# A cap of four blocks under way, and four address layouts, for the last 96 weight blocks of a DMA-fed decoder block

**Trace summary.** The page is one execution under the profiler, slowest core; times in us unless marked ns, Lnnn a source line. Parts: engine busy times, 40 slices in busy tenths (PEclk is TensorE's granted clock), DMA queues, the critical chain, the costliest instruction groups (busy, mean ns, idle before and its releaser), DMA issues.

```text
span 497.3 us, 7308 instructions; the slowest of 8 cores (494.1 to 497.3 us)
## 1 busy us (share of the span) xinstructions
PE 460.6 (93%) x3058; PEld 277.6 (56%) x3058; DVE 149.1 (30%) x231; ACT 146.5 (29%) x244; POOL 30.1 (6%) x37
## 2 busy tenths in 40 slices
PE   0999998899999998999999979999999999999664
PEld 0756572573555554777665528888888333334212
DVE  3645624753331327333231471000000111010012
ACT  5433619413320342233221252333423100001013
POOL 5401200071000000000000000000000000000000
PEclk9999999899999999999999999999999999999999
DMA  8999999999999999999999999999999999999992
GB/s 229 332 332 331 324 334 331 329 320 335 334 314 322 343 339 317 306 341 343 301 335 334 339 298 346 334 330 316 337 337 311 324 344 341 304 336 341 321 320 86
DMA packets 44504, 159.01 MB, mean 320 GB/s; under 512 B 5252, under 2 KB 5510, under 8 KB 44472
## 3 DMA queue, kind: packets, MB, share of 16 engines
q1 hardware_dynamic: 44312, 158.34, 97.3%
q10 hardware_dynamic: 160, 0.21, 0.1%
HBM read 157.99 MB, written 0.54 MB: 319 GB/s over the span
## 4 chain that ended last, share of the span: by engine, by line
PE 79%; DMA 9%; DVE 6%; ACT 3%; issue 2%; SPq 0%; DVEq 0%; ACTq 0%
PE bank L839 30%; PE bank L829 12%; PE bank L830 12%; PE bank L831 11%; DMA raw<-in_w_stream 8%; PE bank L976 6%; PE bank L920 2%; PE bank L1010 2%; DMA cols_sb<-in_cols 1%; DVE slot L1344 1%; PE bank L983 1%; DVE slot L1338 1%; ACT slot L1151 1%; ACT k_swap L1243 1%; PE bank L1040 1%
## 5 line engine op out<-in xcount | busy, mean ns | idle before, releaser
L839 PE MATMUL bank<-raw,h 128*64 128x512 f32 x256 | 117.3, 597 | 0.0
L840 PE MATMUL bank<-raw,h 128*64 128x512 f32 x256 | 117.3, 597 | 0.0
L829 PE MATMUL bank<-slot,slot 128*128 128x512 f32 x128 | 52.9, 413 | 14.4 <-DVE slot L1344 14.4
L839 PEld LDWEIGHTS bank<-raw,h 128*64 128x64 f32 x256 | 32.2, 137 | 59.1 <-issue 58.8
L1338 DVE SCALAR_TENSOR_TENSOR slot<-raw,cols_sb,slot 128x512 fp32r<-128x512 f32 x48 | 36.0, 792 | 59.0 <-ACT slot L1146 58.9
L830 PE MATMUL bank<-slot,slot 128*128 128x512 f32 x128 | 51.2, 400 | 0.0
L831 PE MATMUL bank<-slot,slot 128*128 128x512 f32 x128 | 51.0, 398 | 0.0
L1146 ACT ACTIVATE slot<-raw,cols_sb 128x512 fp32r<-128x512 f32 x48 | 32.0, 715 | 57.6 <-PE bank L831 52.6
L1344 DVE TENSOR_TENSOR slot<-raw,slot 128x1024 fp32r<-128x1024 f32 x24 | 31.2, 1299 | 57.8 <-ACT slot L1151 57.2
L829 PEld LDWEIGHTS bank<-slot,slot 128*128 128x128 f32 x128 | 24.8, 194 | 29.9 <-issue 22.5
L839 PE MATMUL bank<-raw,x_f 128*64 128x256 f32 (+1 forms) x96 | 32.5, 461 | 8.7 <-DMA raw<-in_w_stream 8.3
(11 more groups left out here) (171 smaller groups left out, 602.5 us busy)
## 6 DMA issues: line engine op xcount, KB each, us to landing
raw<-in_w_stream SPq DMA_DIRECT2D x291, 512.0 KB, 18.9
raw<-in_x_t SPq DMA_DIRECT2D x8, 512.0 KB, 14.1
raw<-in_w_stream SPq DMA_DIRECT2D x2, 256.0 KB, 16.8
out<-ple SPq DMA_DIRECT2D x1, 320.0 KB, 2.5
turn_sb<-in_c_turn SPq DMA_DIRECT2D x2, 128.0 KB, 15.6
table<-bias_row SPq DMA_DIRECT2D x8, 32.0 KB, 11.7
out<-ple ACTq DMA_DIRECT2D x1, 192.0 KB, 2.7
onehot<-in_c_onehot SPq DMA_DIRECT2D x1, 66.0 KB
```

The lines of the kernel that those rows point to most:

```text
L829: pe.matmul(acc, st_hi, mv_hi, start=first, stop=False)
L839: pe.matmul(acc[0:OWN, :], st, left, start=first, stop=last)
L840: return pe.matmul(acc[OWN:P, :], st, right, start=first, stop=last)
```

**Starting point.**

- time, median of 3: 499.16 us
- profiled execution, its own time: 499.37 us
- span of its slowest core: 497.3 us (cores: 494.1 to 497.3)
- PE busy: 460.6 us, 93%
- DVE, ACT, POOL busy: 149.1, 146.5, 30.1 us
- DMA queue of the blocks, share of 16 engines: 97.3%
- HBM read: 157.99 MB, 319 GB/s over the span with the writes

**Computes.**

```python
def reference(x, p, g_mix, w_in, w_a, w_b, w_out, g_ple, w_ple_gate, w_ple_proj, rel_bias, g_final):
    h = rms_norm(x, g_mix[0])
    q_a, k_a, v_a, z_a, q_b, k_b, v_b, z_b, g_a, g_b = split(h @ w_in[0])        # w_in: 2048 x 12288
    y_a = moba_attention(q_a, k_a, v_a, rel_bias) * silu(z_a)                    # 8 heads x 128
    y_b = retention(q_b, k_b, v_b) * silu(z_b)                                   # 8 heads x 128
    merged = sigmoid(g_a) * (y_a @ w_a[0]) + sigmoid(g_b) * (y_b @ w_b[0])       # w_a, w_b: 1024 x 2048
    x = x + merged @ w_out[0]                                                    # 2048 x 2048
    hp = rms_norm(x, g_ple[0])
    x = x + sigmoid(hp @ w_ple_gate[0]) * (p[0] @ w_ple_proj[0])                 # 2048 x 2048, 256 x 2048
    return rms_norm(x, g_final)
```

**Modification.** The last 96 blocks move to a second tensor, `w_late`, with four layouts of 24 blocks each. A block is read there as 32 groups of 4 rows of 4 KB. In the first layout groups are 16 KB apart (the rows 4 KB apart, as before); in the second the groups are 20 KB apart; in the third every row is 4352 bytes from the one before; in the fourth the groups are 64 KB apart, and four successive blocks lie in each other's gaps. For these blocks SyncE waits, behind the wait for the slot, for the landing of the block sent four before, so that at most four are under way. The other 204 blocks, the order of the queue, the slots and all steps of the other engines stay.

```diff
+LAYOUTS = (24, 4 * STEP, STEP), (24, 5 * STEP, STEP), (24, 4 * STEP + 256, STEP + 64), (24, 16 * STEP, STEP)
+LATE = sum(n for n, *_ in LAYOUTS)
+ON_THE_WAY = 4
...
+QUEUED = [e[1] for e in QUEUE if e[0] in BLOCKS]
+def late_places():
+    places, at = [], 0
+    for blocks, group, row in LAYOUTS:
+        side = max(group // (4 * STEP), 1) if group % (4 * STEP) == 0 else 1
+        for b in range(blocks):
+            places.append((at + b % side * 4 * STEP, group, row))
+            if b % side == side - 1:
+                at += P // 4 * group
+    return places, at
+LATE_PLACES, LATE_WORDS = late_places()
...
+            def block_of(w):
+                late = w - (len(WEIGHTS) - LATE)
+                if late < 0:
+                    return w_stream[w]
+                at, group, row = LATE_PLACES[late]
+                return bass.AP(w_late.tensor, w_late.offset + at, [[group, P // 4], [row, 4], [1, STEP]])
+
+            sent = 0
             for e in QUEUE:
                 kind = e[0]
                 if kind in BLOCKS:
                     s = e[1]
                     slot_empty(LANDS[s][1])
+                    if sent >= len(QUEUED) - LATE:
+                        raw_wait(sp, QUEUED[sent - ON_THE_WAY])
+                    sent += 1
                     if kind == "xT":
                         src = x_t[e[2]]
                     else:
-                        src = w_stream[W_OF[(kind,) + e[2:]]]
+                        src = block_of(W_OF[(kind,) + e[2:]])
                     semaphore, _ = landing(s)
                     if s == LAST_BLOCK:
-                        sp.dma_start(raw_of(s)[:, 0:CH], src[:, 0:CH]).then_inc(semaphore, 16)
-                        sp.dma_start(raw_of(s)[:, CH:], src[:, CH:STEP]).then_inc(last_landed, 16)
+                        sp.dma_start(raw_of(s)[:, 0:CH], src[:, :, 0:CH]).then_inc(semaphore, 16)
+                        sp.dma_start(raw_of(s)[:, CH:], src[:, :, CH:STEP]).then_inc(last_landed, 16)
                     else:
                         sp.dma_start(raw_of(s), src).then_inc(semaphore, 16)
```

More of the change, by code:

```diff
@@ L447, in shape_constants, with hybrid_block @@
             "c_cols": cols, "c_halves": halves}
-def hybrid_block(nc, w_stream, x_t, p_own, cols, g_final, rel_bias, c_onehot, c_mask, c_turn,
+def hybrid_block(nc, w_stream, w_late, x_t, p_own, cols, g_final, rel_bias, c_onehot, c_mask, c_turn,
                  c_halves, out):
@@ L1596, in stream_blocks, with late_blocks @@
     return blocks
+def late_blocks(blocks):
+    flat = np.zeros(LATE_WORDS, np.float32)
+    for block, (at, group, row) in zip(blocks, LATE_PLACES):
+        for p in range(P):
+            begin = at + p // 4 * group + p % 4 * row
+            flat[begin:begin + STEP] = block[p]
+    return flat
 def unpack(rows):
@@ L1609 @@
     p = given["p"][0, 0]
+    weights = stream_blocks(given["w_in"][0], given["w_a"][0], given["w_b"][0], given["w_out"][0],
+                            given["w_ple_gate"][0], given["w_ple_proj"][0])
     shared = {
-        "w_stream": stream_blocks(given["w_in"][0], given["w_a"][0], given["w_b"][0], given["w_out"][0],
-                                  given["w_ple_gate"][0], given["w_ple_proj"][0]),
+        "w_stream": weights[:-LATE],
+        "w_late": late_blocks(weights[-LATE:]),
         "x_t": np.ascontiguousarray(x.T.reshape(KT // 2, 2, P, S).transpose(0, 2, 1, 3).reshape(KT // 2, P, STEP)),
```

**Estimate beforehand.** The prediction took the DMA stream to bound the kernel's end. To 499.2 us it added 0.5 us for drifting engines and 0 for the address patterns, giving 499.7 us, range 494.5 to 506.

**Outcome.** The kernel now needs 0.81% more time.

The changed kernel takes 502.99 us (median of 10 runs), the kernel before 499.13 us in the same comparison: ratio 1.0081, 95% interval 1.0067 to 1.0095. It is slower by 4 us, 0.8%. The profiled execution took 503.65 us, the span of its slowest core, core 1, is 501.6 us.

A forecast was written before the change was run, and what follows sets the result against it.

The forecast's parts named there:

- That the DMA stream sets the end: Last 96 blocks: engines never idle, about 1.60 us per block, about 153 us; 8.6 us of work follow the last landing.
- the side that was given 0.34: Whole kernel: the changed kernel comes out slower, chance 0.34, beside same 0.37 and faster 0.29.
- its way to about 502 us was slow addressing: One or two stretches of the last 96 blocks: slow addressing costs 3% of 76 us, giving 502 us; slower had 0.34.
- the loss to engines that drift apart: Last 96 blocks, four under way: a little lost where engines drift further apart, 0 to 1%, likeliest 0.5 us.
- the next block joins with 2.3 us to spare: Last 96 blocks: three blocks under way hold 4.8 us of work, a store lands 2.5 us after issue.
- The step that an idle engine leaves its share to the others: 330 to 372 us: 328 to 332 GB/s on every core looks like a memory limit, so other engines use the share.
- The rival for a faster kernel: Last 96 blocks: closer engines raise 328 to 336 GB/s, saving 3.7 us, thus 495.5 us; faster had 0.29.
- That the layouts count nothing: Last 96 blocks: the four address patterns keep rows of 4 KB, expected effect 0.

**Why the time was inside the range and its likeliest value 3.3 us too low.**

**The cause.** The cap of four blocks under way made the kernel 4 us slower. With the same four layouts and the cap taken out, the cores needed 498.9 us against 499.1 of the kernel before in the same round; with eight under way 499.0; with four and the old layout 506.1. The new addresses alone cost nothing.

**That the DMA stream sets the end** was right: the last block landed 4.3 us later (488.70 to 492.98 us), and the chain behind it stayed as it was. The 503.0 us lie inside the range of 494.5 to 506, but 3.3 us above the 499.7 forecast: the loss was 3.9 us where 0.5 was forecast. The forecast set no bound between "same" and "slower". Within 2% the measured 0.8% is no change; by its sign, which is clear of the noise, it is the side that was given 0.34 against 0.37 for no change. That the range held it was in part luck: its way to about 502 us was slow addressing, and the addresses alone cost nothing.

**The term that was mis-sized** was the loss to engines that drift apart. The forecast reckoned that the next block joins with 2.3 us to spare and gave the drift 0.5 us; with the cap the time rose by 3.9 us. In the kernel before, the first and the last of the 16 engines finish the same block 6.2 us apart, four blocks' time. A cap of four, released by the last engine, lets the first be no more than three blocks ahead, and the landings came together to 1.5 us. A cap of eight allows seven: the landings stayed 6.8 us apart, and nothing was lost. The drift had not been looked up, though the landing events of the trace before have it. The Trainium skill, "DMA: Bandwidth & Descriptors", section "Why a DMA increments its semaphore by 16 and not by 1", says that one DMA runs on up to 16 engines that finish independently. The trace agrees with it: the 16 landings of one block lie 6.2 us apart.

**The step that an idle engine leaves its share to the others** was wrong. All cores moved 328 to 332 GB/s in the kernel before, and that was read as a limit that stays filled whatever one engine does. With the cap, engines stood idle mainly where it began (DMA share 0.82 for 10 us on the slowest core); afterwards they were as busy as before (share 1.00) and moved less, 315 GB/s in the next 32 us against 330, over all cores. In the first 10 of these a 4 KB packet took 213 ns instead of 198 in the mean. The median packet took 159 ns in both kernels; the slowest hundredth took over 1.0 us instead of 0.7. The Trainium skill, "HBM Reference", section "Specifications (TRN2)", gives a core about 358 GB/s where both cores of a pair stream. The trace has 330 GB/s, 8% under that, and nearness to such a share did not protect the rate.

**The rival for a faster kernel**, that engines in closer step are served better and reach 336 GB/s, had the right premise and the wrong sign: they did come closer, and the rate fell to 307 GB/s over all cores between 330 and 372 us.

**Where the 4 us arise.** The slowest core lost about 3.4 us by 372 us: the dip of 1.8 us of idle engines and the slow stretch behind it. Both belong to the beginning of the cap: with the cap on the last 48 blocks only they lay behind 411 us, and the kernel lost 2.3 us. Over all cores 2.9 us were lost by 372 us, another 1.9 us by 450 us (321 and 323 GB/s against 330), and nothing from 450 to 480 us (328 GB/s in both). At the end about 2 us came back on the slowest core, since engines in step finish together: the idle shares of the last stretches add up to 0.5 us instead of 2.6. A single drain with no cap behind it has the dip and the slow stretch too, and yet it cost only 0.5 to 1.2 us in all, where the changed kernel cost 4.9 in the same round: most of the net loss comes only when the cap is held.

**That the layouts count nothing** was right without the cap, and not under it: with all rows 4 KB apart the cap cost 7.0 us, with groups 64 KB apart 4.1 us in the same round. In another round the 4 KB layout was 1.4 us slower than the mixture of four. But with the order of the four reversed the stretches did not follow their layouts, so which of them helps is open.

**What stays open** is why more packets are slow under the cap. Closeness of the engines alone does not explain it: in the changed kernel the packets took 213 ns with 1.9 us between landings (340 to 350 us), and 195 ns, less than the 200 of the kernel before, with 1.2 us (470 to 480 us). That engines in step meet in the same part of the memory fits the difference between layouts, but is not shown. The slow 30 us behind the beginning of the cap, the same 306 GB/s with two layouts, are not explained by addresses. Nor was it tried whether the eight cores, which all read at once, slow each other there.

**What to carry to other kernels.**

Before setting a limit on blocks under way, look at how far the DMA engines drift apart, and not at the latency of one DMA alone: count the time from the first to the last of a block's 16 landings, divide it by the time of a block, and leave more blocks than that. Here it was four blocks, a cap of four cost 0.8%, and a cap of eight nothing; how many more are enough was not measured between the two. A DMA share of 1.00 does not say that the rate is whole; read the GB/s beside it, stretch by stretch.

**What the runs showed of the hardware.**

- With some twelve blocks queued, the 16 engines of a core are 5 to 7 us apart on the same block (medians by stretch; single blocks up to 8.9 us), while the DMA share is 1.00. At the end of the stream this costs about 2.6 us of idle shares in the last 6.7 us. Once a single drain has brought them to 1.8 us, they are only 3.8 us apart some 130 us later.
- On the cores shown, the same packets, 4 KB each, moved at 306 to 335 GB/s in the same 32 us, 340 to 372 us, at a DMA share of 0.99 to 1.00. The kernels with 306 to 311 GB/s had a cap of four or had just drained their queue. The median packet took 159 ns in all of them; there were more slow packets at the lower rates.
- The cap also parts the cores: with the order of layouts reversed, the spans of one run went from 501.2 to 508.4 us, and in three of four runs they were 6 to 8 us apart, where those of the kernel before in the same round were 3 us apart (496.6 to 499.6 in one run).
